# A gather by one-hot products: float32 rows against rounded rows plus remainder, with nine instead of ten weight places

## What was changed

The normed rows are kept twice: `hn_hi`, rounded to float32r, in the half of the former place D that held the transposed rows, and `hn_lo`, the remainder, over `hn` itself. ScalarE writes the first after the router's products have read the transposed rows, GpSimd the second. The gather multiplies both with `pick`, in float32r. Place D no longer takes weights; the places that are left go round in the same order, nine of them, in eleven rounds instead of ten. The path for experts with more than 64 tokens transposes with the two parts too.

```diff
-    order, swaps = ["C", 1, 4, "A", 2, 3, 0, 5, "B", "D"], [(), (6,), (5,), (4,), (3,), (2,), (1,), (3, 5), (), ()]
+    order, swaps = ["C", 1, 4, "A", 2, 3, 0, 5, "B"], [(), (6,), (5,), (4,), (3,), (2,), (1,), (3, 5), (), (), ()]
...
-PLACES = list(range(SLOTS)) + ["A", "B", "C", "D"]
+PLACES = list(range(SLOTS)) + ["A", "B", "C"]
...
-        xr_hT = sb("xr_hT", [P, TT * D + KD * T])
+        xr_hT, xr_hT_split = sb_and_split("xr_hT", [P, TT * D + KD * T])
-        hn = sb("hn", [P, TT, D])
+        hn, hn_lo = sb_and_split("hn", [P, TT, D])
+        hn_hi = xr_hT_split[:, TT * D:2 * TT * D].rearrange("p (t d) -> p t d", t=TT)
...
-                if m == "D":
-                    return x_saved, l + 1
...
-                            if 6 * p + i == PLACE_OF.index("D"):
-                                sp.wait_ge(hn2_ready, l * TT + TT)
...
+                for t in range(TT):
+                    pool.wait_ge(hn_hi_ready, l * TT + t + 1)
+                    pool.tensor_tensor(hn_lo[:, t, :], hn[:, t, :], hn_hi[:, t, :].bitcast(F32),
+                                       ALU.subtract).then_inc(hn_lo_ready, 1)
...
-                                   scale=rstd[:, NORM2 + t, 0:1]).then_inc(hn2_ready, 1)
+                                   scale=rstd[:, NORM2 + t, 0:1])
+                act.wait_ge(logits_psum, l * TT + TT)
+                act.drain()
+                for t in range(TT):
+                    act.activation(hn_hi[:, t, :], hn[:, t, :], ACT.Copy).then_inc(hn_hi_ready, 1)
...
-                                     [(hn[:, t, P * c:P * (c + 1)], pick[:, t, :].bitcast(F32)) for t in range(TT)])
+                                     [(part[:, t, P * c:P * (c + 1)], pick[:, t, :])
+                                      for t in range(TT) for part in (hn_hi, hn_lo)])
...
-                        pe.wait_ge(hn2_ready, l * TT + TT)
+                        pe.wait_ge(hn_lo_ready, l * TT + TT)
```

More of the change, by code:

```diff
@@ L180, in hybrid_trunk @@
         chunk_at = {m: ring[:, m, :] for m in range(SLOTS)}
-        chunk_at.update({"A": vq[:, 0:CHUNK], "B": gT[:, :, :].rearrange("p c t -> p (c t)"), "C": qkT[:, 0:CHUNK],
-                         "D": xr_hT[:, :]})
+        chunk_at.update({"A": vq[:, 0:CHUNK], "B": gT[:, :, :].rearrange("p c t -> p (c t)"), "C": qkT[:, 0:CHUNK]})
         pT_flat = pT_split[:, :, :].rearrange("p a b -> p (a b)")
@@ L285, in hybrid_trunk @@
                                                                        sem("merged_hi_ready"), sem("merged_lo_ready"), sem("wo_psum"))
-        x_ready, hn2_ready, ov_hT_psum, ov_hT_sb = sem("x_ready"), sem("hn2_ready"), sem("ov_hT_psum"), sem("ov_hT_sb")
+        x_ready, ov_hT_psum, ov_hT_sb = sem("x_ready"), sem("ov_hT_psum"), sem("ov_hT_sb")
         logits_psum, centred, route_exp, chosen_ready, pos_psum = sem("logits_psum"), sem("centred"), sem("route_exp"), sem("chosen_ready"), sem("pos_psum")
@@ L294, in hybrid_trunk @@
         down_hi_ready = sem("down_hi_ready")
-        comb_psum, logits_read, x_saved = sem("comb_psum"), sem("logits_read"), sem("x_saved")
+        comb_psum, logits_read = sem("comb_psum"), sem("logits_read")
+        hn_hi_ready, hn_lo_ready = sem("hn_hi_ready"), sem("hn_lo_ready")
         x_back_dve, x_back_act = sem("x_back_dve"), sem("x_back_act")
@@ L1452, in _ @@
                     for h in range(2):
-                        last = mm(ps[:, SUM_BANK + 2 * t + h, :], ident[:, :], xr[:, t, 512 * h:512 * (h + 1)],
+                        mm(ps[:, SUM_BANK + 2 * t + h, :], ident[:, :], xr[:, t, 512 * h:512 * (h + 1)],
                                   start=True, stop=False)
-                last.then_inc(x_saved, 1)
                 pe.wait_ge(chosen_ready, l + 1)
@@ L1595, in over @@
                                 for t in range(TT):
-                                    last = nc.tensor.transpose(ps[:, c // 2, T * (c % 2) + P * t:T * (c % 2) + P * (t + 1)],
-                                                               hn[:, t, P * c:P * (c + 1)], ident[:, :])
+                                    last = group(ps[:, c // 2, T * (c % 2) + P * t:T * (c % 2) + P * (t + 1)],
+                                                 [(part[:, t, P * c:P * (c + 1)], ident_r[:, :]) for part in (hn_hi, hn_lo)])
                             last.then_inc(ov_hT_psum, 1)
```

## The program it belongs to

```python
h2 = RMSNorm(x) * ln2_g                       # [256, 1024]
gate = p_group * p_expert                     # [256, 32], two entries per token are not 0
for e in range(32):                           # weights 1024x512, 1024x512, 512x1024 each
    y += (silu(h2 @ w_gate[e]) * (h2 @ w_up[e]) * gate[:, e:e+1]) @ w_down[e]
x = x + y
```

## Baseline

| what | value |
|---|---|
| median of 3 runs | 1360.77 us (1358.99 to 1365.18) |
| the profiled execution's own time | 1362.39 us, span 1360.7 us |
| TensorE matmul busy | 1310.5 us, 96% |
| VectorE, ScalarE, GpSimd busy | 485.1, 304.9, 52.6 us |
| gather's records (with others at the same line and shape) | 127.7 us, 1024 records |
| moved from HBM | 463.37 MB |
| granted TensorE clock, mean | 0.993 of full speed |

### One profiled run, no edit

The page is one execution under the profiler, slowest core; times in us unless marked ns, Lnnn a source line. Parts: engine busy times, 40 slices in busy tenths (PEclk is TensorE's granted clock), DMA queues, the critical chain, the costliest instruction groups (busy, mean ns, idle before and its releaser), DMA issues.

```text
span 1360.7 us, 16862 instructions
## 1 busy us (share of the span) xinstructions
PE 1310.5 (96%) x7239; PEld 787.6 (58%) x7239; DVE 485.1 (36%) x932; ACT 304.9 (22%) x494; POOL 52.6 (4%) x43
## 2 busy tenths in 40 slices
PE   5999998999999999999989999999999999999997
PEld 4789997445444544444368899964544454445442
DVE  4977774212111211111179676731211121112111
ACT  3546542000000000000145555320010001000001
POOL 1220000000000000000013100000000000000000
PEclk9999999999999999999999999999999999999999
DMA  8542449999999999999934435599999999999995
GB/s 241 177 167 95 185 161 403 427 428 426 429 428 424 430 426 429 426 428 424 411 138 170 141 125 186 213 402 429 428 420 427 427 428 428 427 427 427 428 422 228
DMA packets 66995, 465.59 MB, mean 342 GB/s; under 512 B 11074, under 2 KB 12132, under 8 KB 39268
## 3 DMA queue, kind: packets, MB, share of 16 engines
q1 hardware_dynamic: 65984, 464.15, 83.0%
q10 hardware_dynamic: 932, 0.28, 0.1%
HBM read 463.37 MB, written 1.05 MB: 341 GB/s over the span
## 4 chain that ended last, share of the span: by engine, by line
PE 87%; DMA 6%; DVE 2%; SPq 2%; issue 1%; DVEq 1%; ACT 0%; POOL 0%
PE ps L1477 43%; PE ps L1217 12%; PE ps L1231 8%; PE ps L1232 7%; PE ps L1233 7%; DMA ring<-in_w_exp_up_dram 6%; PE ps L1575 4%; PE ps L1545 2%; SPq L358 1%; PE ps L1532 1%; PE ps L1371 1%; PE ps L1308 1%; PE ps L1416 0%; DMA qk_gain<-in_k_norm_fox_g_dram 0%; DVE ring_split L750 0%
## 5 line engine op out<-in xcount | busy, mean ns | idle before, releaser
L1477 PE MATMUL ps<-ring,qkd 128*64 128x512 f32 x1216 | 339.7, 594 | 5.4 <-DMA ring<-in_w_exp_gate_dram 3.4
L1477 PEld LDWEIGHTS ps<-ring,qkd 128*64 128x64 f32 x1216 | 107.5, 137 | 149.8 <-issue 149.5
L1231 PE MATMUL ps<-ring_split 128*128 128x256 f32 (+1 forms) x448 | 154.1, 344 | 10.7 <-DVE ring_split L765 7.1
L1477 PE MATMUL ps<-ring,qkT 128*64 128x512 f32 x512 | 155.8, 595 | 0.0
L1232 PE MATMUL ps<-ring_split 128*128 128x256 f32 (+1 forms) x448 | 148.8, 332 | 0.0
L1233 PE MATMUL ps<-ring_split 128*128 128x256 f32 (+1 forms) x448 | 148.6, 332 | 0.0
L1217 PEld LDWEIGHTS ps<-pT_split,hn 128*128 128x128 f32 x1024 | 119.1, 192 | 26.0 <-issue 26.0
L750 DVE TENSOR_TENSOR ring_split<-ring,ring_split 128x2048 fp32r<-128x2048 f32 (+1 forms) x60 | 127.6, 2145 | 11.2 <-ACT ring_split L542 11.2
L1217 PE MATMUL ps<-pT_split,hn 128*128 128x128 f32 x1024 | 127.7, 278 | 1.5 <-DVE pT_split L1088 1.5
L1119 DVE SCALAR_TENSOR_TENSOR qkT_split<-ps,slot_gate,qkd_split 128x512 fp32r<-128x512 f32 x64 | 48.0, 750 | 206.2 <-ACT qkd_split L658 206.2
L542 ACT ACTIVATE ring_split<-ring 128x2048 fp32r<-128x2048 f32 (+1 forms) x60 | 106.1, 1794 | 8.2 <-DMA ring<-in_w_in_dram 7.5
(11 more groups left out here) (248 smaller groups left out, 1649.0 us busy)
## 6 DMA issues: line engine op xcount, KB each, us to landing
ring<-in_w_exp_down_dram SPq DMA_DIRECT2D x40, 2048.0 KB, 25.5
ring<-in_w_exp_gate_dram SPq DMA_DIRECT2D x38, 2048.0 KB, 21.4
ring<-in_w_exp_up_dram SPq DMA_DIRECT2D x38, 2048.0 KB, 26.0
ring<-in_w_in_dram SPq DMA_DIRECT2D x20, 2048.0 KB, 8.5
qkT<-in_w_exp_gate_dram SPq DMA_DIRECT2D x8, 2048.0 KB, 23.0
vq<-in_w_exp_up_dram SPq DMA_DIRECT2D x8, 2048.0 KB, 20.1
gT<-in_w_exp_up_dram SPq DMA_DIRECT2D x6, 2048.0 KB, 19.0
xr_hT<-in_w_exp_up_dram SPq DMA_DIRECT2D x6, 2048.0 KB, 22.4
```

The costliest lines, as they stand in the source:

```text
L1231: mm(out_ap, a_hi, b_hi, start=(i == 0), stop=False)
L1477: last = mm(ps[half, bank, :], a[:, half], b[e], start=(i == 0), stop=(i == len(parts) - 1))
```

## On the chip

New time over old: 1.016, so slower.

The changed kernel takes 1383.72 us (median, 1381.27 to 1385.85) against 1361.53 us for the kernel before: 22.2 us more, ratio 1.016 with a 95% interval of 1.013 to 1.0191. The forecast was 1362.5 us, a change of less than 0.5%.

A forecast was written before the change was run, and what follows sets the result against it. Weight transfers were taken to set each expert stage's end. From 1360.8 us, minus 3 for the quicker gather, plus 5 for the lost place and added work, gave 1362.8; predicted 1362.5 us, range 1356 to 1371.

The forecast's parts named there:

- 3 us gained by a quicker gather: Expert stages: about 1.5 us a layer survives where TensorE is again on the chain, minus 3 us in all.
- the weights bound the stage: Expert stage: weight transfers, 29.4 us a pair against TensorE's 27.5, set the end; nearly all gather savings become waiting.
- the place given up opens a gap: Start of expert stage without place D: stream runs dry at about 242.4, gap 1 to 2 us; further on 0 to 2.
- the new work behind the routing: Two ScalarE copies and two GpSimd subtractions behind the routing work, priced at 0 to 1 us a layer.
- The sum: Whole kernel: 1360.8 - 3 + 5 = 1362.8 us, with the tenth transfer waiting for place C at 241.95.
- TensorE's clock might fall in new waits for weights: Early pairs of each layer: stream runs dry, clock falls, 5 us a layer more, 1373 us; slower by over 0.5%: 0.18.
- The worth of the two-pass gather: Gather in each expert pair: thirty-two rounded products replace sixteen float32, about 2.7 us, saving some 1.2 us on TensorE.
- The price of 0.085 us a product: Between first combine and next product at 273.37: 0.34 us for four rounded products, about 0.085 us each.
- the last pair or so of each layer: End of each layer's expert stage: TensorE is again on the chain, so about 1.5 us a layer of saving survives.

## Looking back

### Why the prediction was wrong

The forecast was 1362.5 us in a range of 1356 to 1371: 3 us gained by a quicker gather and 5 us lost by the place given up and the work behind the routing. Measured were 1383.72 us, 22.2 us more than the kernel before.

The main cause: the stream of weights sets the end of each expert stage, and with the change it stands nearly still for a while at the start of both stages. In the first 60 us of the first stage and the first 64 us of the second it moved 345 and 355 GB/s in place of 428, which is 11.6 + 10.9 = 22.5 us of stream, for 22.2 us measured. Two things met: the buffer place that was given up, and a release of the next place (C) that came 10.4 us late in the first layer and 9.3 us in the second. With nine places alone the kernel took 1365.49 us (3.0 us more than before), with ten places and all of the new work 1374.24 us (11.7 more), and with both 1383.72 us (22.2 more): more than the sum of the two, 14.7 us. TensorE's late start by itself, less the 3 us a layer that it used to wait for weights, would give 13.4 us.

Point by point:

- That the weights bound the stage, so that a quicker gather would only turn into waiting: right. In mid-stage both kernels move 427 to 428 GB/s, and the changed kernel's critical chain runs through a weight transfer twice in the first layer, in pieces of 30.53 and 31.88 us. These are the transfers' times and not time in which TensorE stood still: its own waits for chunks came to 4.9 us in the first stage and 6.2 us in the second. The bound was a narrow one: in the kernel before these waits were only 3.3 and 3.0 us.
- That the place given up opens a gap of 1 to 2 us a layer, and up to 2 more further on: right for the place alone. With nine places and nothing else changed the stretches lost 2.0 and 2.1 us, and no loss showed further on (427 GB/s over the next 340 us).
- That the new work behind the routing (two copies on ScalarE, two subtractions on GpSimd) costs 0 to 1 us a layer: this step failed. The sum took the release of place C from the kernel before, at 241.95; it came at 253.07. While GpSimd made the remainder (two subtractions, 4.65 us), two routing operations of VectorE with two inputs each took 2.01 and 2.32 us instead of 0.23 and 0.16. In the second layer two others took 2.24 and 1.93 us. Nothing waited for the remainder, but making it held up the engine that the gather does wait for. Without the subtraction, all else kept, the kernel took 1368.79 us, 14.9 us less.
- That TensorE's clock might fall in new waits for weights, as the way to a slower kernel: the clock did matter, but in another wait. It fell at the start of the stage, before the weights ran dry. TensorE waited 2.76 us in the first layer for the routing, after a stretch with a granted clock of 0.52, and then ran the first gather and half of the gate products at half speed, 1.2 of 2.4 GHz: 7.05 us in place of 3.81, and 6.02 in place of 3.62. In the second layer the clock was 1.00 until the wait, which was 5.25 us long, and the gather behind it ran at 0.50. With six products more in that wait the gather ran at full clock, and the kernel took 1375.42 us, 8.3 us less.
- The worth of the two-pass gather, 1.2 us a pair: mis-sized. It measured 3.77 - 3.68 = 0.09 us a pair. The price of 0.085 us a product came from 0.34 us in which two of the four products have only 4 columns; thirty-two products of 128 columns, each with its own load of 128x128, take 3.68 us, 0.115 us each. The sixteen float32 products before show as thirty-two records too, with thirty-two loads, so the number of loads stayed the same, and the loads start 0.11 us apart in the new gather. That the loads set this pace is argued from these rows; no run changed the loads alone. The Trainium skill, "TensorE: Matmul & The Clock Gate", section "LDWEIGHTS (loading the stationary operand)", gives a load as the number of its columns over 1.2, in ns, by which 128 columns make an estimate of 107 ns; the measured 115 ns lies near it. With 0.09 us a pair the gain of 3 us in the sum, worked out from the last pair or so of each layer, comes to some 0.2 us. That term accounts for about 3 of the 21 us by which the forecast missed.

The Trainium skill, "SBUF — State Buffer", section "Who interferes with whom", says that VectorE and GpSimd share a pair of ports under an exclusive lock, that a VectorE instruction with two SBUF inputs contends with a GpSimd instruction that reads SBUF, and that a `tensor_reduce` on this chip never contends. This trace agrees: the four held operations have two inputs in SBUF, and each ended within 0.15 us of the end of a subtraction (GpSimd's time for the two taken as two halves). Between the two held operations of the second layer lies a reduction, and it isn't held:

```profile
911.24 2.24 DVE L1066 SCALAR_TENSOR_TENSOR rest_x<-is,lg_x 128x64 f32<-128x64 f32 x1
913.55 0.22 DVE L1068 TENSOR_REDUCE best_x<-rest_x 128x8 f32<-128x64 f32 x1
913.85 1.93 DVE L1070 TENSOR_TENSOR is_x<-rest_x,best_x 128x64 f32<-128x64 f32 x1
```

(VectorE's timeline of the changed kernel; GpSimd's two operations ran from 911.05 to 915.69.) TensorE's wait behind them:

```profile
917.32 0.34 PE L1462 MATMUL ps<-chosen,tri_strict_r 128*128 128x64 f32 x1 [5.25 <-DVE chosen L1080]
```

What stays open: why the granted clock already fell to 0.79 and 0.52 at 225 to 235 us in the first layer of the changed kernel, ahead of the long wait. Kernels without the subtraction show such dips too (0.70 with nine places alone) and are back at 1.00 by 235 us. Open is also how the loss falls on the layers: 11.6 and 10.9 us of stream lost against 8.5 and 14.2 us of time.

### What to carry to other kernels

Where a stream of transfers sets the end, cost a change by when it lets the next buffer go, and add the delays up to that release together with the loss of buffers: each may be covered alone and not with the other. Work that nobody waits for is still on the path if it holds up the engine that somebody waits for (4.65 us of GpSimd in each layer were worth 14.9 us here), so look at what the critical engine does in the same microseconds before placing elementwise work on GpSimd. Splitting a float32 product of 128 columns into two rounded ones, each with a new stationary tile, gained 0.09 of 3.77 us; price such a change by a measured row of that same shape.

### What the runs showed of the hardware that was not expected

- A VectorE operation of 128x64 elements with two inputs in SBUF took 2.0 to 2.3 us in place of 0.23 us beside a GpSimd subtraction of 128x1024 float32 (2.3 us each).
- More work made the kernel quicker: six products of 384 columns in TensorE's wait, 4.03 us in each layer, took 8.3 us off the changed kernel (1383.72 to 1375.42), and the gather and gate products ran at full clock.
- Half clock lasted through 10 us of unbroken work: from 240 to 250 us TensorE was busy all the time at a granted clock of 0.50, and full clock came back between 250 and 255 us.
